# Two transformer blocks in one kernel: bound's chain, convolution, first units and last unit in a new order

## What was changed

The rows for the bound (lb_param) are loaded ahead of the second feed-forward, and their chain on VectorE and ScalarE runs among the last products of that feed-forward. In the recurrence the convolution moves up to step LEVELS - 2, the transposes of u into that step, and those of b to the one behind it. The first unit of six stages goes in a new order (low_last): its high-by-high products first, quarter by quarter, then those with the input's low part, then those with the weights' low part; in four of the stages the transposes of the second half of the input stand between. The last down unit goes by token tile, and each tile is added, normalised and stored by itself, the last one in halves. The diff is cut to its core.

```diff
--- before.py
+++ after.py
...
-                sp.wait_ge(sem("out_ready"), tb + 1)
-                sp.dma_start(io["out"][tb], xn[:, tb, :]).then_inc(sem("stored"), 16)
-            sp.wait_ge(sem("stored"), 16 * TB)
+            sp.wait_ge(sem("out_ready"), 2)
+            sp.dma_start(io["out"][0], xn[:, 0, :]).then_inc(sem("stored"), 16)
+            sp.wait_ge(sem("first_half_out"), 1)
+            sp.dma_start(io["out"][1][:, 0:512], xn[:, 1, 0:512]).then_inc(sem("stored"), 16)
+            sp.wait_ge(sem("out_ready"), 3)
+            sp.dma_start(io["out"][1][:, 512:1024], xn[:, 1, 512:1024]).then_inc(sem("stored"), 16)
+            sp.wait_ge(sem("stored"), 16 * 3)
...
                 split[0] += 18
                 split_to(dn + 1 + RING)
                 gate_hi(UP - 1, g0 + UP, slice(2 * UP - 2, 2 * UP))
+                if f == 1:
+                    act.wait_ge(sem("lb_diff"), 1)
+                    act.activation(lb_p[:].rearrange("p a n -> p (a n)"), lb_p[:].rearrange("p a n -> p (a n)"), ACT.Exp)\
+                        .then_inc(sem("lb_exp"), 1)
 
                 load_table(ACT.Sqrt)
                 split_to(dn + UP)
@@ -963,25 +981,24 @@
...
-            act.dma_start(rows[:, 0, :], io["final_norm"].to_broadcast([P, D])).then_inc(sem("final_loaded"), 16)
-            ffn(1)
-            split_to(W_IN2 + 2)
-
-            used(W_DN[1] + UP - 1)
-            for dst, src, name in [(const2, io["const2"], "const2_loaded"),
+            for dst, src, name in [(rows[:, 0, :], io["final_norm"].to_broadcast([P, D]), "final_loaded"),
                                    (lb_p.rearrange("p a n -> p (a n)"), io["lb_param"].to_broadcast([P, D]), "lb_loaded"),
                                    (head_row, io["hgrn_out_norm"].to_broadcast([P, 512]), "head_row_loaded")]:
                 act.dma_start(dst, src).then_inc(sem(name), 16)
-            pre_norm("mix2T", x_added(("down", 1), 0), col("mix_norm"), W_IN2)
+            ffn(1)
+            split_to(W_IN2 + 2)
+
+            split_T("mix2T", col("mix_norm"))
+            used(W_DN[1] + UP - 1)
+            act.dma_start(const2, io["const2"]).then_inc(sem("const2_loaded"), 16)
+            norm_stats(x, x_added(("down", 1), 0))
+            split_to(W_IN2 + 3)
...
-                if step == 5:
-                    streamed_out(5, "zb", zb_sb)
-                if step == LEVELS - 1:
+                if step == LEVELS - 2:
                     for j in range(2):
                         b = filled(act, f"uT{j}")
                         act.activation(uT.rearrange("p (c t) -> p c t", t=T + 2)[:, 2 * j:2 * j + 2, 2:T + 2],
                                        b[:, :].rearrange("p (c t) -> p c t", t=T), ACT.Copy).then_inc(read_sem(f"uT{j}"), 1)
-            b = filled(act, "cross")
-            act.activation(crossT, b[:, :], ACT.Copy).then_inc(read_sem("cross"), 1)
-            load_table(ACT.Silu)
+                    streamed_out(5, "zb", zb_sb)
             for j in range(2):
                 read_out(act, f"bT{j}")
                 used(W_IN2 + 12)
                 act.activation(hT_hi[:, 4 + 2 * j:6 + 2 * j, :], conv[:, 2 * j:2 * j + 2, :], ACT.Copy)\
                     .then_inc(sem("conv_hi"), 1)
+            b = filled(act, "cross")
+            act.activation(crossT, b[:, :], ACT.Copy).then_inc(read_sem("cross"), 1)
+            load_table(ACT.Silu)
...
+
+            for tb in range(TB):
+                for c in range(2):
+                    read_out(act, ("down", 2, tb, c))
+                    act.activation(y_ffn[:, tb, c * 512:(c + 1) * 512], x[:, tb, c * 512:(c + 1) * 512], ACT.Square,
+                                   accum_out=half_ss[:, c, tb:tb + 1]).then_inc(sem(f"last_ss{c}"), 1)
+                act.wait_ge(sem("last_ss1"), tb + 1)
+                act.wait_ge(sem("last_mean"), tb + 1)
+                act.activation(row_rms[:, tb:tb + 1], half_ss[:, 1, tb:tb + 1], ACT.Sqrt, scale=1.0 / D,
+                               bias=half_mean[:, tb:tb + 1]).then_inc(sem("last_rms"), 1)
+            act.wait_ge(sem("last_gained"), 1)
+            act.wait_ge(sem("last_rstd"), TB)
+            act.activation(xn[:, 1, 0:512], xn[:, 1, 0:512], ACT.Copy, scale=row_rstd[:, 1:2]).then_inc(sem("first_half_out"), 1)
...
+                if f == 1:
+                    dve.wait_ge(sem("lb_loaded"), 16)
+                    chain(dve.tensor_tensor(lb, lb_p[:, 0, :], lb_p[:, 1, :], ALU.max))
+                    dve.tensor_tensor(lb_p[:], lb_p[:], over_heads(lb, 2, 512), ALU.subtract).then_inc(sem("lb_diff"), 1)
+                    low_to(dn + 5)
+                    dve.wait_ge(sem("lb_exp"), 1)
+                    chain(dve.tensor_tensor(lb, lb_p[:, 0, :], lb_p[:, 1, :], ALU.add))
+                    low_to(dn + 6)
+                    chain(dve.reciprocal(lb, lb))
+                    low_to(dn + 7)
+                    chain(dve.tensor_tensor(lb, lb, lb_p[:, 0, :], ALU.mult))
+                    chain(dve.tensor_scalar(one_lb, lb, -1.0, 1.0, ALU.mult, ALU.add))
+                    chain(dve.memset(scT, 0.0))
...
-            for level in range(LEVELS + 1):
+            for level in range(LEVELS):
                 if level % 2 == 0:
                     for blk in range(TB):
                         for hp in range(2):
                             read_out(dve, ("decay", level // 2, blk, hp))
                 decayed(level)
-                if level == LEVELS:
-                    convolution()
+                if level == LEVELS - 1:
+                    decayed(LEVELS)
                 if level:
                     keep_pairs(level - 1, ("pairs", level - 1))
-                if level == LEVELS:
-                    gated_convolution()
-                else:
-                    low_to(W_IN2 + 9 + level)
+                low_to(W_IN2 + 9 + level)
+                if level == LEVELS - 2:
+                    convolution()
                 if level == 4:
 
                     dve.wait_ge(split_used, W_IN2 + 10)
@@ -1661,6 +1689,8 @@
                     for tb in range(TB):
                         dve.scalar_tensor_tensor(out=zc_sb[:, tb, :], in0=bank_of(("zu", tb))[:, :], scalar=rstd[:, tb:tb + 1],
                                                  in1=zc_sb[:, tb, :], op0=ALU.mult, op1=ALU.mult).then_inc(read_sem(("zu", tb)), 1)
+            gated_convolution()
...
+            def last_add(tb, c):
+                key = ("down", 2, tb, c)
+                xs = x[:, tb, c * 512:(c + 1) * 512]
+                dve.scalar_tensor_tensor(out=xs, in0=bank_of(key)[:, :], scalar=0.5, in1=xs, op0=ALU.mult, op1=ALU.add)\
+                    .then_inc(read_sem(key), 1)
+
+            def last_mean(tb):
+                dve.wait_ge(sem("last_ss0"), tb + 1)
+                dve.tensor_scalar(half_mean[:, tb:tb + 1], half_ss[:, 0, tb:tb + 1], 1.0 / D, EPS, ALU.mult, ALU.add)\
+                    .then_inc(sem("last_mean"), 1)
+
+            def last_rstd(tb):
+                dve.wait_ge(sem("last_rms"), tb + 1)
+                dve.reciprocal(row_rstd[:, tb:tb + 1], row_rms[:, tb:tb + 1]).then_inc(sem("last_rstd"), 1)
+                dve.wait_ge(sem("last_rstd"), tb + 1)
+
+            def last_out(tb, c):
+                d = slice(c * 512, (c + 1) * 512)
+                dve.scalar_tensor_tensor(out=xn[:, tb, d], in0=x[:, tb, d], scalar=row_rstd[:, tb:tb + 1], in1=rows[:, 0, d],
+                                         op0=ALU.mult, op1=ALU.mult).then_inc(sem("out_ready"), 1)
+
             dve.wait_ge(sem("final_loaded"), 16)
-            for tb in range(TB):
-                dve.scalar_tensor_tensor(out=xn[:, tb, :], in0=x[:, tb, :], scalar=rstd[:, tb:tb + 1], in1=rows[:, 0, :],
-                                         op0=ALU.mult, op1=ALU.mult).then_inc(sem("out_ready"), 1)
+            dve.wait_ge(sem("last_products"), 1)
+            last_add(0, 0)
+            last_add(0, 1)
+            last_mean(0)
+            dve.wait_ge(sem("last_products"), 2)
+            last_add(1, 0)
+            last_rstd(0)
+            last_out(0, 0)
+            dve.wait_ge(split_used, W_DN[2] + UP)
+            last_add(1, 1)
+            last_mean(1)
+            read_out(dve, ("down", 2, 1, 0))
+            dve.tensor_tensor(xn[:, 1, 0:512], x[:, 1, 0:512], rows[:, 0, 0:512], ALU.mult).then_inc(sem("last_gained"), 1)
+            last_out(0, 1)
+            last_rstd(1)
+            last_out(1, 1)
...
+            def low_last(stage, v, half, outs, first, last, after_high=None, after_input_low=None):
+
+                pe.wait_ge(hi_ready, v + 1)
+                s = v % RING
+                quarters = (2 * half, 2 * half + 1)
+                weights = lambda w, q, e: w[:, s, (2 * (q % 2) + e) * 512:(2 * (q % 2) + e) * 512 + 512]
+                for q in quarters:
+                    pe.wait_ge(sem("T_hi"), T_HI[stage, q])
+                    for e in range(2):
+                        for tb, out in enumerate(outs):
```

(136 more changed lines are left out.)

## The program it belongs to

```python
# second block, x is (1, 256, 1024)
x = x + 0.5 * swiglu_2(rms_norm_2(x, ffn1_norm[l]), ffn1_gate[l], ffn1_up[l], ffn1_down[l])
h = rms_norm_2(x, mix_norm[l])
z = h @ w_in[l]                       # zq, zf, zi, zg, zb, zc, zu: 512 columns each
lb = lb_all[l]                        # cumsum(softmax(lb_param)): "the bound"
f = lb + (1.0 - lb) * jax.nn.sigmoid(zf)
logf, kk, q = jnp.log(f), 1.0 - f, jax.nn.silu(zq) * HGRN_DK ** -0.5
o_h = hgrn2_chunkwise(q, kk, zi, logf)            # "the recurrence"
y_hgrn = o_h * rsqrt(mean(o_h^2)) * g_h * silu(zg)
y_conv = zb * causal_depthwise_conv(zc * zu, conv_w[l])
x = x + jnp.concatenate([y_hgrn, y_conv], axis=-1) @ w_out[l]
# attention over 256 memory rows: q from x, out through w_o_mem
x = x + att @ w_o_mem[l]
x = x + 0.5 * swiglu_2(rms_norm_2(x, ffn2_norm[l]), ffn2_gate[l], ffn2_up[l], ffn2_down[l])
return rms_norm_2(x, final_norm)
```

## The kernel as it stood

| | before |
|---|---|
| median of 3 runs | 1061.64 us (1059.79 to 1061.7) |
| the profiled execution | 1061.17 us |
| its span | 1059.4 us |
| PE (matmul) busy | 1020.1 us, 96% |
| PEld (weight load) busy | 834.7 us, 79% |
| DVE (VectorE) busy | 596.0 us, 56% |
| ACT (ScalarE) busy | 494.4 us, 47% |
| DMA | 188.71 MB, mean 178 GB/s |

### Profiler output for the unedited kernel

The page is one execution under the profiler, slowest core; times in us unless marked ns, Lnnn a source line. Parts: engine busy times, 40 slices in busy tenths (PEclk is TensorE's granted clock), DMA queues, the critical chain, the costliest instruction groups (busy, mean ns, idle before and its releaser), DMA issues.

```text
span 1059.4 us, 13255 instructions
## 1 busy us (share of the span) xinstructions
PE 1020.1 (96%) x5148; PEld 834.7 (79%) x5148; DVE 596.0 (56%) x689; ACT 494.4 (47%) x598; POOL 0.2 (0%) x4
## 2 busy tenths in 40 slices
PE   4989999999999999999999999999999999999996
PEld 3867876897788888888888887788878778888885
DVE  4186386766755554475555545857666456555543
ACT  6253446646543444364444433674346445444431
POOL 0000000000000000000000000000000000000000
PEclk8999999999999999999999999999999999999998
DMA  9928585003554555556555555443243236455541
GB/s 370 417 88 321 208 299 217 28 1 120 199 188 170 198 187 174 194 181 212 183 187 184 184 198 191 163 178 136 80 159 130 109 119 217 181 189 186 179 159 40
DMA packets 26542, 188.71 MB, mean 178 GB/s; under 512 B 2944, under 2 KB 3200, under 8 KB 3968
## 3 DMA queue, kind: packets, MB, share of 16 engines
q1 hardware_dynamic: 25920, 185.63, 48.2%
q10 hardware_dynamic: 576, 2.43, 0.6%
HBM read 187.00 MB, written 1.05 MB: 178 GB/s over the span
## 4 chain that ended last, share of the span: by engine, by line
PE 90%; DVE 5%; ACT 2%; issue 1%; DMA 1%; SPq 0%; DVEq 0%; ACTq 0%
PE bank L1739 25%; PE bank L1741 25%; PE bank L1740 25%; PE bank L1814 2%; DVE w_lo L1129 2%; PE bank L2118 1%; PE bank L1795 1%; PE bank L2011 1%; PE bank L2000 1%; DMA raw<-in_weights 1%; PE bank L2211 1%; ACT w_hi L626 1%; PE bank L2322 1%; PE bank L2048 1%; PE bank L2027 1%
## 5 line engine op out<-in xcount | busy, mean ns | idle before, releaser
L1129 DVE TENSOR_TENSOR w_lo<-raw,w_hi 128x2048 fp32r<-128x2048 f32 (+1 forms) x149 | 338.6, 2276 | 272.5 <-ACT w_hi L626 272.4
L626 ACT ACTIVATE w_hi<-raw 128x2048 fp32r<-128x2048 f32 x148 | 283.1, 1916 | 261.2 <-PE bank L1741 249.4
L1739 PE MATMUL bank<-w_hi,hT_hi 128*128 128x512 f32 (+1 forms) x848 | 335.2, 395 | 7.5 <-issue 5.0
L1741 PE MATMUL bank<-w_hi,hT_lo 128*128 128x512 f32 (+1 forms) x848 | 329.7, 389 | 0.0
L1740 PE MATMUL bank<-w_lo,hT_hi 128*128 128x512 f32 (+1 forms) x848 | 329.3, 388 | 0.0
L1739 PEld LDWEIGHTS bank<-w_hi,hT_hi 128*128 128x128 f32 x848 | 159.7, 188 | 47.2 <-issue 10.9
L1741 PEld LDWEIGHTS bank<-w_hi,hT_lo 128*128 128x128 f32 x848 | 159.6, 188 | 33.6
L1740 PEld LDWEIGHTS bank<-w_lo,hT_hi 128*128 128x128 f32 x848 | 159.8, 188 | 31.3 <-issue 0.2
L1739 PE MATMUL bank<-w_hi,gT_hi 128*128 128x512 f32 x264 | 103.3, 391 | 0.0
L1741 PE MATMUL bank<-w_hi,gT_lo 128*128 128x512 f32 x264 | 102.8, 389 | 0.0
L1740 PE MATMUL bank<-w_lo,gT_hi 128*128 128x512 f32 x264 | 102.7, 389 | 0.0
(11 more groups left out here) (286 smaller groups left out, 993.2 us busy)
## 6 DMA issues: line engine op xcount, KB each, us to landing
raw<-in_weights SPq DMA_DIRECT2D x156, 1024.0 KB, 4.8
arena<-in_first_mods SPq DMA_DIRECT2D x8, 1024.0 KB, 18.0
memV<-in_own_mods SPq DMA_DIRECT2D x8, 1024.0 KB, 4.8
arena<-in_const ACTq DMA_DIRECT2D x1, 1088.0 KB, 5.0
memV<-in_mem SPq DMA_DIRECT2D x1, 1024.0 KB, 6.8
x_res<-in_x SPq DMA_DIRECT2D x1, 1024.0 KB, 18.0
arena<-in_ctx SPq DMA_DIRECT2D x1, 1024.0 KB, 13.8
out<-xn SPq DMA_DIRECT2D x2, 512.0 KB, 2.7
```

The source lines that it names most:

```text
L626: act.activation(w_hi[:, v_slot, :], raw[:, u_slot, :], ACT.Copy).then_inc(hi_ready, 1)
L1129: ins = dve.tensor_tensor(w_lo[:, v_slot, n], raw[:, u_slot, n], w_hi[:, v_slot, n].bitcast(F32), ALU.subtract)
L1739: pe.matmul(out, hi, rhi, start=start, stop=False)
L1741: return pe.matmul(out, lo, rhi, start=False, stop=stop)
```

## Measured

The kernel needs nearly the same time, 0.31% less.

Over seven runs each, the kernel before took 1060.09 us in the median (1059.68 to 1061.72) and the changed one 1057.11 us (1055.78 to 1059.09). The ratio is 0.9969, with a 95% interval of [0.9957, 0.9981]: faster, but by less than a third of the forecast, and outside its range of 1048 to 1056. The ratio and the spans of the two profiled executions give 3.3 us, the two medians 3.0 us.

What follows compares the result with a forecast made beforehand. The matmul engine was taken to bound the kernel, busy for 96% of the span. Gaps 6.5, mixer's input 2.8 and tail 1.6 sum to 10.9 us off the measured 1061.6: 1050.7 us, range 1048 to 1056.

Steps and rivals of the forecast that it cites:

- The gaps ahead of first products: TensorE's waits at stage starts, for transposes, a weight's low part and a bank: three quarters of 8.7 us go, 6.5 us.
- strongest way to the other side: Second feed-forward: VectorE late with weights, TensorE starves and its clock falls for a while, 1065 us; chance of slower 0.03.
- The mixer's input: Second mixer's input: 1.3 us of waiting and 1.5 us of nine slow products go, 2.8 us.
- Convolution inside the recurrence's steps: Within the 8.7 us: 1.1 us for a late bank and 2.0 us ahead of the mixer's output unit, where a rest stays.
- The tail: Behind the last product: by token tile, 4.6 us becomes about 3.0 us, so 1.6 us less.

## Looking back

### Why the prediction was wrong

**Main cause.** The change was built so that most of what the new first units win is lost again a unit later. In three stages (the second mixer's input, the memory attention's queries, the last feed-forward) it moves the transposes of the input's second half behind eight products. VectorE then stands idle for 1.9 us in the middle of the input's split, and what follows in its program, the low parts of two units' weights (w_lo) among it, comes later; TensorE finishes its first unit early and waits for them. In the first feed-forward it also drops the early making of the first unit's w_lo, which now comes behind the whole split of the input. With only these two placements put back, and the new order of products kept, the kernel took 1050.2 us, at a ratio to before of 0.9894 [0.9875, 0.9913] against 0.9969 [0.9957, 0.9981] for the change as made: the placements cost 7 to 8 us (7.1 by the spans of one execution each, 8.0 by the ratios). With only the transposes put back it took 1052.75 us, with only the w_lo put back 1055.73 us.

**The gaps ahead of first products: the step that failed.** The prediction took 8.7 us of TensorE's waits, and let three quarters, 6.5 us, go once the high parts were issued ahead with the second half's transposes behind them. It priced what TensorE does ahead of a wait, and not what the move does to the engines that release the next one. Of the 8.7 us, 3.0 went, in three waits that other parts of the change removed or shortened: for w_lo behind the bound's chain, for a bank, and ahead of the mixer's output unit. The waits at first units, 4.7 us of the 8.7 and the 1.5 us at the mixer's input, became 8.7 us: 6.9 for w_lo and 1.8 for the input's high part. The queries' stage went from 29.47 to 30.52 us, and the last feed-forward from 188.35 to 190.25 us. The trace of before already held the reason. VectorE in its last feed-forward:

```profile
...
873.74 6.73 DVE L1129 TENSOR_TENSOR w_lo<-raw,w_hi 128x2048 fp32r<-128x2048 f32 x3 [2.05 <-ACT w_hi L626]
...
```

The w_lo of the third unit is the first of these three and ended at 876.03; TensorE took up that unit at 876.17. There was no slack for 1.9 us more. That w_lo had itself waited 2.05 us for ScalarE's high part of the same weights (w_hi), which stands behind the root of the norm, and that behind VectorE's squares. So the shift reaches this unit through both engines.

The term was also too large for the new order with its placements put right. With both put back, 1.7 us of waits ahead of transposes, 1.9 us for w_lo and the 1.0 us ahead of the output unit are left, 4.6 us: 4.1 us of the 8.7 are gone and not 6.5.

The forecast did name a VectorE late with weights as its strongest way to the other side, but in the second feed-forward, for the bound's passes. That stage took 192.08 us in both kernels, so the bound's chain found its room there.

**The mixer's input.** Forecast were 2.8 us for a wait of 1.53 us and nine products at the lower clock, besides this stage's share of the 8.7 us. The stage lost 2.76 us, but that this is so near 2.8 is chance. The low clock is gone (over 656 to 662 us the granted clock was 0.72 before and is 1.00 now), and so is a later wait of 0.89 us behind the bound's chain, but 1.2 us of new waits for w_lo stand in the stage. With all first units in the old order and the bound's part kept it lost 3.75 us, which is about the 2.8 and the 0.9 together: this part of the forecast held. With the new order and the transposes ahead it lost 4.57 us.

**Convolution inside the recurrence's steps.** The 1.1 us wait for a bank went and the 2.0 us wait ahead of the output unit fell to 1.0 us, as ScalarE still splits those weights behind the cross copy and a table load. The stretch is 2.55 us shorter, 2.1 us of it by these two waits. This step was right, and so was the rest that it kept.

**The tail.** Forecast were 1.6 us, measured about 1.9 us (9.4 us from the last product's start to the end before, 7.5 in the changed kernel and in the four made from it). The forecast took 1055.03 us for the end of the last scaling; the first of two ended there, and the second at 1056.23, so the tail was 5.8 us long from the last additions' start and not 4.6. The 3.0 us forecast for the new one came out at 2.9. That saves 2.9 us and not 1.6, but the last addition began 1.1 us behind the last product's start where it had begun 0.4 us behind it, and what follows the last scaling took 0.4 us more. So that 1.6 lies near 1.9 is partly luck.

**A cost that was not in the sum.** In the first feed-forward, the wait grew only from 1.72 to 1.98 us, but TensorE's clock then fell, and eight products took 3.24 us where they take 1.97 us with the wait removed. Most of that stage's 1.90 us is this. The forecast counted the lower clock in its sum only as something to win at the mixer's input, and as a loss only in the second feed-forward.

The Trainium skill, "PSUM — Partial Sum Buffer", section "Engine vs sequencer instructions", says that the queues of ScalarE and VectorE are strictly first in, first out. The trace agrees: in the changed kernel's queries the w_lo at 795.27 us, whose w_hi ScalarE had finished at 785.37, stood behind operations on the input's low part (hT_lo) that waited 1.88 us for theirs.

### What to carry to other kernels

Where one engine makes the operands of several units of another in a fixed order, a piece of work moved on the consumer moves everything behind it on the producer. Before moving a transpose or a load behind other work, follow what it feeds down the producer's program to the operand with the least slack, and compare that slack with the shift. To fill a wait, move forward products whose operands are ready, and leave ahead of them the transposes that feed the splitting engines: with the new order and the transposes ahead, the queries took 28.68 us, against 29.47 before and 30.52 with the transposes behind eight products.

### What the runs showed of the hardware

The length of a single wait did not tell whether TensorE's clock would fall. At the start of the first feed-forward, it stayed at 2.4 GHz behind a wait of 1.72 us in the kernel before, and fell to 1.2 GHz behind one of 1.87 us (the changed kernel with all first units in the old order) and behind ones of 1.98 us (the changed kernel, and the same with the transposes ahead). But behind the 2.02 us ahead of the mixer's output unit in the kernel before it stayed at 2.4 GHz, and at the mixer's input it was low behind waits of 0.56 and 1.53 us with eight transposes between. Each fall cost about 1.7 us, as much as the wait itself. What decides between these cases was not tested.

Nor was the clock the same in every execution of one kernel. Of the seven of the changed kernel, the three with a mean granted clock of 0.997 took 1055.8 to 1057.0 us, and the four with 0.993 to 0.995 took 1057.1 to 1059.1 us. Only the profiled ones show where it was low, so a loss to the clock in one stage, as in the first feed-forward, is known for one execution of each kernel.

The Trainium skill, "TensorE: Matmul & The Clock Gate", section "What's actually happening", lists these two levels as the states that one sees, says that activity releases the lower one, and that the same kernel can show a different number of products at the lower clock from run to run. All six traces have the two levels alone, and the differing mean clocks above are in line with the last. The starts 0.43 us apart at the lower level agree with the 426.7 ns that its section "Wait — 56ns, not 53.3ns?" gives for 512 columns; at the higher level it gives 215.7 ns, and these products start 0.23 us apart, so here the measurement is used.
